# New orders of the same steps on all five engines of a hybrid decoder layer

## The diff under test

Only the five order strings are new. `rows()`, every step and what it waits for, the number of steps of each kind, all tiles and buffers are as before. A step's bank among the three `W` follows from its place in TensorE's string. The first 30 letters of TensorE's string and its last 14 are the same in both.

```diff
 PE_ORDER = (
-    "bbabbdcchchihccihhichcidhidiodoieopfefelkgpgekclphrbbfrigjdgoobdobplfkcchcjrhkppolcirohhicopfpoodoidfpphikglcieo"
+    "bbabbdcchchihccihhichcidhidiodeifpoefoekgplgekchlprbfbirgjoodgobdpblfkcchcjrhkpopilcrohiophcfpddiofoopphikglcieh"
...
-    "pgpoopoppopoopopopgpoopoppopopopoopqpoopqpooppopoopopqppqqqqq")
+    "pgpopooppooppopoopgpoopoppooppopoopqooppqpopooppoopopqppqqqqq")
 ACT_ORDER = (
-    "aaaaaacbbbbbbbccmcdmegdmegdhifjfdhjbikeaafcgfmmcimeabhbjbghjibkmmbmmegccaeghmfimbjdfmmahfjbkmiefadmbgmmehjidmdma"
+    "aaaacbabbbbbabcccmdegdmegdmhfijfdhjbikeaafgcmfmciaembhbjbghjimbkmbmegaccmeghmfimbdjfmhajfbmkmiefadmbgmmeahidmdmj"
...
 DVE_ORDER = (
-    "bcbcbbccaddddfgfgfbhgifhfghggfjjhfigihibhcchlmnlolumnokkjlufppgujwddqwhbbrksccokddqrufgfsbfowgjjpcuhfwggphqqrrsf"
+    "bbcjcabdbccdddfgfgfhgfhgfibhiggfhifbghhihlumjclnomnlokcklpujfjupgwddbqhrwcskbcokdqdrfsbgfufogwpuhcjfwgphqjrgfqsr"
...
 POOL_ORDER = (
-    "aaaafbcbecbcbbcbccabcadddghhbcgfgaaddgbachhbcbcddbgcbacdegbcghaghbcdagbdchgdbcbchdabcggdbbaccbcdbcbcgdadghgadghd"
+    "aaaabcbcbcbecabbccfbcddahdghbcgagadbacdhbhgfcbgdcbcdbcgadgbchhgabdcabegcdhdbgcbahcdbcbdgcggbbccadbcbcgdadggadhhd"
...
 SP_ORDER = (
-    "afaaaaeccccababccceacdebfdebacadcccbeabdeacbbdacdceceadccdbbceccaedceccadeabcbcdebccadcabeababccddeeccadebccccde"
-    "facbdacecbbadedcecbaccaccbcdeacbbdedccedeccccdcdcedeeccdcdceecdccecdedd")
+    "aaefcaacaaccbaccecdbeadcbebadcdbaceecbcaadbecdbcaccedabccecdcebaadcecccbdbfaecbddaceccecdbaebabdecaccadcccccbdae"
+    "fcbecadadbecebbcccadceadebcbadcbcceddcecdceccccedcecdcdedecccedccecdedd")
```

More of the change, by code:

```diff
@@ L92 @@
-ACT_ORDER = (
-    "aaaaaacbbbbbbbccmcdmegdmegdhifjfdhjbikeaafcgfmmcimeabhbjbghjibkmmbmmegccaeghmfimbjdfmmahfjbkmiefadmbgmmehjidmdma"
[L94 to L98, removed]
@@ L99 @@
-DVE_ORDER = (
-    "bcbcbbccaddddfgfgfbhgifhfghggfjjhfigihibhcchlmnlolumnokkjlufppgujwddqwhbbrksccokddqrufgfsbfowgjjpcuhfwggphqqrrsf"
[L101 to L106, removed]
+    "bbabbdcchchihccihhichcidhidiodeifpoefoekgplgekchlprbfbirgjoodgobdpblfkcchcjrhkpopilcrohiophcfpddiofoopphikglcieh"
@@ new lines @@
+    "ooqgipqpkgcqhqpooflgppieqjpcqqoohfoopkleepicppoojchdhpkoolpcpioqhioopccdiopphhcfhpoopddpioocipcpohiophkogpiepoif"
+    "pmeooqpqnpoopglpoopqooppqpkoopgoolpfpegeooppcpoohjpccphoopkfioopmdlppdooihpjqlpccoopnqkoopipqhphpooqcipoopcphoop"
+    "fphpoodpoopfpioopcpoophikpioopdiploopmgplpooqooknppqqooppgpoopgpoopepooeppqoopqppooqfpoopgooppqjpoomkplopepoopep"
+    "oopfpoopjoppolnopqpoopcpopokphoopgpoopgipooegpgooppcpoofphcpoopcpoophlhopopfkpooipqooppcpkooiplqqpopfhcoopjhopqk"
+    "poolifipcipdphoojedicodhdkelpepcidoohqqpiccoqpfhdoohppciqpookhpcpdooihpgpiflcieoophqckqidqhqlfppogioopeggjpoocpl"
@@ new lines @@
+    "foophqpjkeipeooqpdokpplccphooqqiphoopccioopchpdhoohpfpicpicoophfphpooicopkophilediiookpplmgqdnfppgoojgpoopqpoogp"
+    "eplooqppeooepqpoocpdmoophpfkppoocqhoopncicphdijpoopcoohppqkioophpqlpoopqooppcidpoophfoopcppifoophcpoohpiiploopgp"
+    "ooikepkdplmoopqppoonqpooqpepopooppoopfopjpooplmoppoqooppeookppgpoopqpoopfnpoopjoopqppkooppoopqpopooppoqlppooepoo"
+    "pgpopooppooppopoopgpoopoppooppopoopqooppqpopooppoopopqppqqqqq")
+ACT_ORDER = (
+    "aaaacbabbbbbabcccmdegdmegmdhfijfdhjbikeaafgcmfmciaembhbjbghjimbkmbmegaccmeghmfimbdjfmhajfbmkmiefadmbgmmeahidmdmj"
+    "bmgmbchmjimbmkmbbcmmbegmamccmbmbmmhfmdaegmdmmjmmlfmmaimmmmhfjimkedmdfmmbamgbmbmhmejmmiccmgimbbmlmhjmmkmmbmmbmmae"
+    "gmmmmcegmmbmmmhmcimmimfmalhmjmmmmmjffmmmdammmdkmmmmfaemmgmhmmmmdimmdemmgmmmilmmjbmmmhmfjmmfkmfmdammbfmegmmmbbmmm"
+    "imegmhmjmmbhmjimkmebmagmmhmiembacmjgdcmbcchdijdmabcmkbbmmaegmcmbhmmbcmfegimbdmjmabhjckimaefdmmfgfmbmieamghmjddmm"
+    "cihmbjbmmkmbmbmbmcmegambbmmegmmbhmmdicjhmifjmkcelafmmfmgmamfmdmmidmmdmbmcmmhmebmjlbbmcmmmbgmmhmjmimmkmbmmcmegmbm"
+    "emgmbmmmimfhmdhjmcmmjimmlkmmmmmdmmemgmmmimmmmdmfhmmmmemmgmjlmmmmmhjmmmmkmmmmdifmmmmmmmmfmmmmmmmmmmmmmmmm")
@@ new lines @@
+DVE_ORDER = (
+    "bbcjcabdbccdddfgfgfhgfhgfibhiggfhifbghhihlumjclnomnlokcklpujfjupgwddbqhrwcskbcokdqdrfsbgfufogwpuhcjfwgphqjrgfqsr"
+    "muhnsobghimukhfpgnlcvokhjvukbfigcvqvjrspkbhuclvfevvgoqerlpulhsfgjofgubchfgvuhfqfhgprqgfsiurgmbisnhihfofghcugkhlh"
+    "tlubvjjcmviuknbovcvukpeeilqrlpkfsibgufqgofrjhstpuhgiocvffjvihugvpgqvrfhgufsqmgbnjorsuhfghichmhnuotkvbvvucikkbjpu"
+    "lpcvjlqqrvvrskbuvoteulpesloufvgckkqhrulipkfkqsjmngoffgjurjgbsmhpnvofhuivpcvgqrfsqgobvchrsjhfhjgbpcluhofegeiiullb"
+    "hfcugvvuhqfrpfvsbqgumgnoufhvgucrfghujskhmhnfoglpvbufcvhvgqvrsbpckihluqjkkojrsfgubvehloeulvpijjffgpuvvhgciqfhfqrg"
+    "fuiggrsshmnhfgfuigobhmfgnholuhhcptkvquijbrckskvkbocluivlpejqevliufpgtrfvugfhfghsfogiuvghvvuhqfpriqjsgrmnshfogjum"
+    "fnghhpkohultivuviqrpvsjqluojtprvulvksouvuvqvrkupsqkurlsvuvvuvvvvv")
@@ L107 @@
 POOL_ORDER = (
-    "aaaafbcbecbcbbcbccabcadddghhbcgfgaaddgbachhbcbcddbgcbacdegbcghaghbcdagbdchgdbcbchdabcggdbbaccbcdbcbcgdadghgadghd"
-    "gbgcbhdcabgcdhbcbcdbgabcdgcbcdggdaghhdgadddggbhchadgadbcbcgbghdhbaccbcdabcgdgdbcdhghabcddggbcgdbcgadbcdbcgbchgah"
-    "bgcdadbcggdhgadhbcgbcdbcbcdbcbbcdacgbchhdggagdadgbgdcbcghbcdbcbhcdgbdgbccgbcdghhdgdgdgdhdghdggdgdgdg")
+    "aaaabcbcbcbecabbccfbcddahdghbcgagadbacdhbhgfcbgdcbcdbcgadgbchhgabdcabegcdhdbgcbahcdbcbdgcggbbccadbcbcgdadggadhhd"
+    "bbcdgcbachggdhbgbccdbbcgdgacbcddhggadhagddagdgbgchhddbcbcagbchdhggabcbcdabcdgbchdgadhbcddgabcgdgbcgdgbcbcdgbhach"
@@ L111 @@
+    "bcdagdbgcghaddhbcgbcgdbcbgcbdcbbcdbccahhdgadaggdgbcdbcbdhgcgbbhgcdcbcdbcbcdghgghddgdgdgghdhddgdgdggg")
 SP_ORDER = (
-    "afaaaaeccccababccceacdebfdebacadcccbeabdeacbbdacdceceadccdbbceccaedceccadeabcbcdebccadcabeababccddeeccadebccccde"
-    "facbdacecbbadedcecbaccaccbcdeacbbdedccedeccccdcdcedeeccdcdceecdccecdedd")
+    "aaefcaacaaccbaccecdbeadcbebadcdbaceecbcaadbecdbcaccedabccecdcebaadcecccbdbfaecbddaceccecdbaebabdecaccadcccccbdae"
+    "fcbecadadbecebbcccadceadebcbadcbcceddcecdceccccedcecdcdedecccedccecdedd")
```

## The computation

```python
def hybrid_layer(x, c, ...):                       # x (16, 2048, 1024) f32, D_LRU = D_ATTN = 512, 8 heads of 64
    shift, scale, gate = split(silu(c) @ w_ada + b_ada, 3)
    h = rms_norm(x, norm_g) * (1 + scale) + shift
    xl, gl, q, k, v, ga = split(h @ w_in)          # six parts of 512 columns
    xl = causal_depthwise_conv(xl, conv_w, conv_b) # 4 taps
    y_lru = rg_lru(xl, ...) * silu(gl)             # block-diagonal gates, linear recurrence over the sequence
    q, k = rms_norm(q), rms_norm(k)                # per head
    # each query: the 3 past blocks of 256 keys with the largest q.mean(k), and its own block, causally
    y_att = moba_attention(q, k, v) * silu(ga)
    return x + gate * (concat(y_lru, y_att) @ w_out)
```

## The kernel as it stood

| | |
|---|---|
| time, median of 3 runs | 813.94 us (lowest 813.4) |
| profiled execution, span of the slowest core | 812.6 us (the 8 cores: 804.5 to 812.6) |
| TensorE busy | 731.0 us, 90% |
| ScalarE / VectorE busy | 555.8 us, 68% / 547.3 us, 67% |
| GpSimd busy | 357.6 us, 44% |
| HBM traffic | 101 GB/s over the span |
| first projection that needs the q and k weights | starts at 56.07 us |

### Profiler output for the unedited kernel

How to read it: one execution, slowest core, us unless ns; L and a number is a source line. 1 busy time by engine, 2 the same in 40 slices (tenths; PEclk the granted TensorE clock), 3 DMA queues, 4 the chain that set the end, 5 groups by cost and what they waited for, 6 DMA issues and landing times.

```text
span 812.6 us, 20177 instructions; the slowest of 8 cores (804.5 to 812.6 us)
## 1 busy us (share of the span) xinstructions
PE 731.0 (90%) x6672; PEld 380.8 (47%) x6672; DVE 547.3 (67%) x1139; ACT 555.8 (68%) x733; POOL 357.6 (44%) x352
## 2 busy tenths in 40 slices
PE   0247988899999999999999999999999999999985
PEld 0223444444455555555545544445554555555442
DVE  1125676888888877766466878887888677753344
ACT  2112565765767879888978866677777678878970
POOL 7107344753683446431316476745661465212110
PEclk9969999999999999999999999999999999999998
DMA  8999956155144603334133153453115211130313
GB/s 177 177 211 167 158 73 117 20 131 134 28 95 115 154 28 73 102 92 105 58 72 69 41 157 102 124 125 123 48 39 153 77 57 38 37 105 6 115 39 128
DMA packets 68167, 78.56 MB, mean 97 GB/s; under 512 B 45921, under 2 KB 52193, under 8 KB 68066
## 3 DMA queue, kind: packets, MB, share of 16 engines
q1 hardware_dynamic: 58178, 62.06, 28.5%
q0 software_dynamic: 9888, 15.21, 12.9%
HBM read 65.18 MB, written 16.78 MB: 101 GB/s over the span
## 4 chain that ended last, share of the span: by engine, by line
PE 75%; DMA 10%; ACT 4%; issue 4%; DVE 3%; POOL 2%; SPq 1%; ACTq 0%; DVEq 0%; POOLq 0%
PE W L397 24%; PE W L528 12%; PE W L420 11%; PE S L488 8%; PE OB L515 8%; DMA WI<-w_in 6%; PE S L494 4%; ACT PT L624 2%; DMA X<-x 2%; PE W L431 2%; PE W L444 2%; PE W L439 1%; DMA out<-X 1%; PE W L426 1%; PE W L410 1%
## 5 line engine op out<-in xcount | busy, mean ns | idle before, releaser
L397 PE MATMUL W<-HT,WI 128*128 128x512 bf16 x1024 | 246.2, 386 | 13.5 <-DMA WI<-w_in 10.4
L624 ACT ACTIVATE PT<-S 128x1024 bf16<-128x1024 f32 x224 | 222.4, 1022 | 44.2 <-PE S L494 24.6
L906 POOL TENSOR_TENSOR PT<-PT,CB 128x512 bf16<-128x512 bf16 x64 | 81.7, 1277 | 199.3 <-ACT PT L620 199.3
L894 POOL TENSOR_TENSOR RSC<-SM 128x8 bf16<-128x8 f32 x64 | 112.3, 1756 | 100.4 <-DVE SM L693 92.8
L397 PEld LDWEIGHTS W<-HT,WI 128*128 128x128 bf16 x1024 | 95.5, 99 | 123.0 <-issue 27.6
L515 PEld LDWEIGHTS OB<-KV,PT 128*128 128x128 bf16 x2176 | 90.5, 97 | 57.9 <-issue 33.9
L515 PE MATMUL OB<-KV,PT 128*128 128x65 bf16 x2176 | 109.1, 194 | 4.5 <-ACT PT L624 2.7
L420 PE MATMUL W<-WI,HT 128*128 128x512 bf16 x480 | 112.6, 379 | 0.1
L488 PE MATMUL S<-QR,KV 64*128 64x256 bf16 (+1 forms) x1152 | 102.4, 266 | 5.5 <-ACT PT L624 5.1
L688 DVE COPY TMP<-W 128x512 f32<-128x512 f32 x64 | 43.8, 688 | 43.7 <-ACT SQ L555 40.3
L528 PE MATMUL W<-WO,YL 128*128 128x512 bf16 x256 | 66.6, 383 | 3.2 <-DMA YA<-Y 2.6
(11 more groups left out here) (115 smaller groups left out, 1011.6 us busy)
## 6 DMA issues: line engine op xcount, KB each, us to landing
X<-x SPq DMA_DIRECT2D x63, 512.0 KB, 4.6
out<-X SPq DMA_DIRECT2D x32, 512.0 KB, 3.2
WI<-w_in POOLq DMA_DIRECT2D x5, 1024.0 KB, 59.0
KV<-w_ada POOLq DMA_DIRECT2D x8, 512.0 KB, 23.1
KV<-w_ada POOLq DMA_DIRECT2D x2, 1024.0 KB, 58.9
WO<-w_out POOLq DMA_DIRECT2D x1, 2048.0 KB, 21.8
WI<-w_in POOLq DMA_DIRECT2D x8, 128.0 KB, 33.4
YA<-Y SPq DMA_TRANSPOSE x64, 3.5
```

The lines of the kernel that those rows point to most:

```text
L397: o = e.matmul(wb(st)[:, :], WI[:, kt, ft * 128:(ft + 1) * 128], HT[:, n % 2, kt, :], start=(kt == 0), stop=(kt == 7))
L624: e.activation(PT[:, g % 2, :], S[g % 2][:, :], AF.Exp).then_inc(a_ex.sem, a_ex.tick(g))
L894: e.tensor_tensor(RSC[:, c:c + 8], sm(S_SSQS + c, S_SSQS + c + 8), bcast(sm(S_NHALF), [[0, 8]]), ALU.pow).then_inc(g_rsc.sem, g_rsc.tick(( ...
L906: e.tensor_tensor(p, p, bcast(TRI, [[0, 2], [0, 2], [1, 128]]), ALU.mult).then_inc(g_tri.sem, g_tri.tick(H))
```

## Expected

TensorE was taken to bound the kernel, with 82 us idle, some 31 us of it open to change. Winning a tenth gave 814 - 3 = 811 us, 8 times in 10 between 803 and 818 us.

## Measured

New time over old: 1.0353, so slower.

The kernel with the new orders takes 842.48 us (median of 4; 840.55 to 844.85) against 813.67 us for the kernel before on the same chip: a ratio of 1.0353 (95% interval 1.0323 to 1.0384), 28.8 us slower.

The account below looks back on a forecast made before the run.

Parts of the forecast that it names:

- the 82 us of idle time: Whole kernel: TensorE is busy 731 of 813 us, so another order can touch only the remaining 82 us.
- The start stays as it is: Before 56 us: about 45 us of TensorE idle time stays, behind the q and k weight load, 10.16 to 55.93 us.
- The end stays as it is: After 780 us: about 6 of 10 us idle are fixed; last four output projections start at 798.24, take 8.77 us.
- the 31 us of idle time between: Idle time spread thinly over 740 us between start and end; a tenth is won net, 3 us.
- The way to the other side: Second chunk's transposes: TensorE waits up to 9.42 us for its third load of x, queued later on sync; about 822 us.

## Afterwards

### Why the prediction was wrong

I forecast 811 us, within 803 to 818, and the new orders take 842.5 us, 28.8 us more than the 813.7 us of the old ones. The main cause is where two engines collide. When one of VectorE's large operations with two SBUF operands and an operation of GpSimd overlap, the one that started second is lengthened by what the first still has to run, less 0.14 to 0.2 us, and the new orders put such pairs on results that TensorE waits for. I replaced those VectorE operations by reductions of one operand, which were not lengthened by GpSimd (the convolution, the recurrence and the residual sum are then left out of the result). The new orders then took 819.1 us and the old ones 807.7 us: 23.4 us gained against 4.2 us, for the same cut in VectorE's busy time (27.7 and 25.2 us). So 17.4 of the 28.8 us go with the collisions. The other 11.4 us are only in part explained. The new order of the sync queue, put into the old kernel alone, cost 9.6 us, and 8 to 9 us where the collisions were gone, so it may be the larger share of them. But its largest wait there, some 5 us for a transposing copy at 552 us, is not in the new kernel, whose own long wait of that kind is at the end (5.5 us) and fell to 2.6 us when only VectorE's and GpSimd's steps were moved. How the 11.4 us divide stays open.

- **TensorE bounds the kernel, and order can touch only its idle time.** Right as far as the kernel before goes, at 731.0 us busy. But I read the 82 us of idle time only as what could be won. An order can also add to it, and this one did: 103.0 us (843.3 less 740.3). TensorE's busy time itself rose by 9.3 us with the same matmuls, which I had taken as fixed: the largest groups of matmuls hold nearly the same time as before (line 397 243.4 against 246.2 us, line 515 110.8 against 109.1), so it is less overlap between neighbouring steps and not slower matmuls. That part was not tested by itself.
- **The start stays as it is.** Right, and slightly better: the q and k projections start at 54.21 instead of 56.07 us, and after 160 us TensorE had done 3.7 us more work than before.
- **The end stays as it is.** Nearly right: the last projections take 9.62 us instead of 8.77. But the wait for the transposing copy ahead of them grew from 2.6 to 5.5 us. The sync queue's order does not explain that: in the old kernel with the new sync string it was still 2.6 us.
- **Of the 31 us of idle time between, a tenth is won, because the strings mostly swap neighbours.** This is the step that failed. I took 3 us of idle time to be won and put what the new order could add at nothing. Between 240 and 720 us TensorE had been idle for only 6.6 us, so hardly anything was to be won there; it became 25.8 us. The reading of the strings was also too mild: VectorE's moves 609 of its 737 steps, 81 of them by more than six places and one by 39. And small moves are not harmless either. With TensorE's, ScalarE's and the sync queue's new strings kept, moving 128 of VectorE's 737 steps and 91 of GpSimd's 324 by at most six places brought 842.5 down to 824.3 us (16.6 us by the ratios to the kernel before). I had not looked at the spread within VectorE's and GpSimd's groups, though the trace of before showed it: a mean of 1756 ns for GpSimd's power of line 894 and 783 ns for its product of line 916, against medians of 1644 and 672 ns.
- **The way to the other side: a late third load of x, 822 us.** The load did move, from 45.5 to 100.70 us. But the transposes at 116 us did not wait for it. The sync queue's order does cost time, at other places: the transposing copies of the attention output, for which TensorE waited 8.7 us in the old kernel with the new sync string and 2.6 before. I named the right queue and the wrong item. That this string alone gave 821.5 us in the old kernel, next to my 822, is luck, since it came from another wait.
- **The range and the chances.** I gave 0.03 to slower by over 2%, and it was 3.5% slower. I judged an order by the idle time that it could remove, and had no term for what it could add; for a schedule in which TensorE waits for next to nothing the second is the larger.

### What to carry to other kernels

An order for five engines that is to be tight must be made with the real lengths, collisions included. The total of the lengthening was nearly the same in both kernels (72 and 79 us). Taking 50 and 55 us of it away won 4 us in one and 23 us in the other, so the total does not tell the price; what the bounding engine waits for does. When VectorE and GpSimd both work on SBUF, look for groups whose mean lies above their shortest. Then give the operation that TensorE waits for a form that was not lengthened here (an operand in PSUM, or a reduction), or a place where the other engine rests. A single SBUF operand is not enough: the casts of line 766, which have one, were lengthened, from a median of 427 ns to 1,340 at most. In a queue that takes its items in order, keep a copy that the bounding engine needs ahead of stores, reloads and prefetches that can wait.

### What the runs showed of the hardware

- A VectorE operation of 128x512 that starts inside a GpSimd one takes its normal time or up to 1 us more, by its operands. Under the new orders the product of line 792 (two SBUF operands) took 1,647 ns at most, with a median of 684; the one of line 711 (one operand in PSUM) stayed between 730 and 749 ns.
- GpSimd's power on 128x8 elements (line 894, median 1,642 ns) is lengthened, up to 2,610 ns, when it starts inside a colliding VectorE operation, but does not hold VectorE back once it runs: none of 200 convolution taps of line 755 that began inside it with over 0.3 us of it to run, on all cores of both traces, was lengthened. The scaling of line 682 (bf16 to bf16) was lengthened by GpSimd's masking product of line 906 in 20 of 20 pairs, and that product by the scaling in 0 of 12, though the product of line 916 was in 8 of 8. For the power, and for the scaling with the masking product, the trace does not show the lock that the Trainium skill, page "SBUF — State Buffer", section "SBUF: two separate sides", describes as held for the whole instruction by whoever starts first.
- A VectorE reduction over an innermost length of one is not lengthened by GpSimd here: 672, 676 and 687 ns (shortest, median, longest) for the 32 of line 770 with 512 elements each, beside an unchanged GpSimd program. A product of the same size has a median of 684 ns. In the three runs with the six reductions none of 717 that began inside a GpSimd operation (the power of line 894 apart) with over 0.3 us to run was lengthened.
